# Input projection of a two-layer diffusion trunk: float32 products against three products of rounded high and low parts

## The chip, the cores and the metric

One core of a Trainium2 chip runs the whole step as one program. The metric is the device time of one execution in microseconds (us). Runs of one kernel agree to about 0.2%. The profile was taken of one execution, whose own time stands beside its span.

## What is computed

Two layers work on 128 context tokens and 512 latent tokens of width 1024, kept together as T = 640 columns. Each layer starts with a combined input projection; its outputs feed four mixers (a conformer convolution, a gated linear attention "GLA", a gated delta net "GDN", and a short gated convolution). Cut to what matters here:

```python
def _layer(x, mod, p, ffn, s0_gla, s0_gdn, latent):
    sh1, sc1, g1, sh2, sc2, g2 = jnp.split(mod, 6, axis=-1)
    m, st_gla, st_gdn = _mixer(x * (1 + sc1) + sh1, p, s0_gla, s0_gdn, latent)
    x = _layer_norm(ALPHA * x + g1 * m, p['ln1_g'], p['ln1_b'])
    ...

def _mixer(h, p, s0_gla, s0_gdn, latent):
    u = h @ p['w_in']                 # 1024 x 3372
    (a_val, a_gate, gq, gk, gv, gg, glr, dq, dk, dv, dgate, dbeta, ddec, sb, sc, sx) = jnp.split(u, idx, axis=-1)
    a = _dwconv(a_val * jax.nn.sigmoid(a_gate), p['conv_w']) + p['conv_b']      # 31 taps
    ...                               # GLA: decays from glr @ w_lr; GDN: 3-tap conv and SiLU on dq, dk, dv
    y_sc = sb * _dwconv(sc * sx, p['sc_conv_w'])                                # 3 taps
    return jnp.concatenate([a, y_gla, y_gdn, y_sc], axis=-1) @ p['w_out'], st_gla, st_gdn
```

All arrays are float32.

## The kernel before

**Layout.** Channels lie on the 128 partitions, tokens along the row: `x` and `h` are 8 row blocks (`k`) of 640 tokens. Weights stream through `ring`, six slots of 1408 columns; a block of the input projection fills 1024 of a slot, so its last 384 columns are free then. SyncE loads a block as soon as TensorE has counted the slot's last user in `ring_used`. Each stage is a block of five instruction streams, one per engine, in written order, with a barrier at its end. Every wait is on a semaphore.

**Ahead of the projection** (`small_weights`): in layer 0 x is transposed into place and the first modulation vectors are computed, while SyncE loads the blocks of `w_ada` and then the first six of `w_in`. In both layers VectorE (even row blocks, L558) and ScalarE (odd, L570) write the modulated trunk h = x·(1 + scale) + shift. In layer 0 GpSimd builds masks during the projection.

**The projection** (`project_in`) is a list of units for TensorE. 26 of them are tiles of 128 output channels, numbered 0 to 25 in this order: aval (0, 1), agate (2, 3), gq, gk, sb, sc, sx (4 to 13), dq, dk, dv (14 to 19), gv, gg, dgate (20 to 25). After tile 3 comes one narrow unit (44 channels, for the low-rank input and the GDN's gates, L679). Four low-rank units (L670) make the GLA's decays; they stand after tiles 9, 11, 13 and 15. A tile is 8 row blocks times two float32 matmuls of 512 and 128 columns (L688); the trace shows each of these as two passes. Four PSUM pairs take the units in turn.

**ScalarE** copies every finished unit out (L755), and for a low-rank unit runs a chain of Abs, Exp, Ln and Exp (L718 to L740) in turns with VectorE. From tile 20 on it applies one SiLU after each copy (L765), so that one is left behind the last.

**VectorE** first multiplies the gated conformer input (L780), then runs 62 steps of its convolution (L788, L792), which need tiles 0 to 3 alone. Then come its half of the four decay chains (L800 to L827), the short convolution for two channel groups (L836 to L844), and six three-tap convolutions for the GDN (L856, L859). It takes no part in the matrix products.

**The feed-forward stage** of layer 0 and the output projection already multiply in three products. Each weight block and each row is copied into a rounded high part (type fp32r, ScalarE, L2182) and a low part, value minus high (VectorE, L2215). `split_products` (L1845) then adds high·high, high·low and low·high, each in two halves of 320 columns. x itself is next read in `project_out`.

## Time and profile before

| | us |
|---|---|
| median of 3 runs (2906.22 to 2912.68) | 2909.59 |
| the profiled execution | 2909.43 |
| its span | 2907.6 |
| TensorE busy in the span | 2472.5 (85%) |
| VectorE, ScalarE, GpSimd busy | 958.7, 719.1, 297.3 |

The profile is read by stage: layer 0's projection lies from 58.7 to 300.3 us, layer 1's from 1281.7 to 1524.5, layer 0's feed-forward products from 777 to 1248. "Granted clock" is the share of TensorE's 2.4 GHz; it has two levels, and 0.50 is the lower, 1.2 GHz. Matmuls overlap their neighbours, so a mean duration is longer than the distance from one to the next. In brackets behind an instruction stands how long its engine was idle before it, and whom it waited for.

### The profile page before, as it was taken

To read this page: it belongs to the slowest core of one execution; us is meant where nothing else is said; L and a number is where in the kernel's file an instruction comes from. 1 tells how busy PE (TensorE), PEld (TensorE's weight loads), DVE (VectorE), ACT (ScalarE), POOL (GpSimd) and SP (SyncE) were. 2 spreads that over 40 slices of the span, in tenths; PEclk is the share of its full clock that TensorE was granted. 3 is DMA by queue.
4 is the path that set the end of the run, shared out by engine and by line. 5 is a ranking of instruction groups with operands and counts; after the bars stand their busy time and mean duration, and the time that the engine had idled before them with its cause. 6 is when DMAs were issued, how large, how long until landed. Compare 5 with 4: busy or idle time off the path is not lost. (4 is left out here: it accounts for less than half of the span.)

```text
span 2907.6 us, 48276 instructions
## 1 busy us (share of the span) xinstructions
PE 2472.5 (85%) x20678; PEld 2027.4 (70%) x20679; DVE 958.7 (33%) x1681; ACT 719.1 (25%) x1152; POOL 297.3 (10%) x458
## 2 busy tenths in 40 slices
PE   5999678997699999979995798857794999889981
PEld 4555468887599999945554787846793444889981
DVE  1623243543522222227323565421111000222125
ACT  1141241223422122131513323231111000222124
POOL 3300011110300000100000121111001000111003
PEclk8999888997899999989998898868897999999996
DMA  8122035581123123201220000215572232999872
GB/s 212 51 58 58 19 96 142 138 214 37 51 75 99 53 74 95 64 15 51 58 61 9 6 3 2 59 42 153 151 227 61 80 89 64 258 260 257 237 210 112
DMA packets 535314, 290.91 MB, mean 100 GB/s; under 512 B 22226, under 2 KB 528436, under 8 KB 535091
## 3 DMA queue, kind: packets, MB, share of 16 engines
q1 hardware_dynamic: 519280, 265.32, 33.8%
q0 software_dynamic: 15520, 22.11, 2.3%
q8 instruction: 189, 3.10, 0.5%
q14 instruction: 34, 0.28, 0.0%
q10 hardware_dynamic: 291, 0.10, 0.0%
HBM read 289.56 MB, written 29.36 MB: 110 GB/s over the span
## 5 line engine op out<-in xcount | busy, mean ns | idle before, releaser
L2436 PE MATMUL psum<-h_after,ring 128*128 128x128 f32 (+3 forms) x2816 | 481.8, 335 | 7.0 <-DVE h_after L2595 7.0
L2436 PEld LDWEIGHTS psum<-h_after,ring 128*128 128x128 f32 x2816 | 395.9, 195 | 93.4 <-issue 83.7
L688 PE MATMUL psum<-h_after,ring 128*128 128x512 f32 (+1 forms) x832 | 229.3, 438 | 15.4 <-PEq L515 15.4
L2452 PE MATMUL psum<-u_closing,ring 128*128 128x128 f32 (+3 forms) x1408 | 236.6, 330 | 0.0
L688 PE MATMUL psum<-h_first,ring 128*128 128x512 f32 (+1 forms) x832 | 228.1, 437 | 5.0 <-PEq L515 5.0
L2452 PEld LDWEIGHTS psum<-u_closing,ring 128*128 128x128 f32 x1408 | 193.6, 191 | 42.1 <-issue 41.9
L688 PEld LDWEIGHTS psum<-h_after,ring 128*128 128x128 f32 x832 | 127.3, 193 | 117.1 <-issue 116.6
L2601 DVE TENSOR_TENSOR u_closing<-work_closing,psum 128x640 f32<-128x640 f32 x88 | 72.3, 821 | 402.1 <-PE psum L2436 402.1
L688 PEld LDWEIGHTS psum<-h_first,ring 128*128 128x128 f32 x832 | 126.7, 192 | 106.0 <-issue 105.5
L1845 PE MATMUL psum<-ffn_trunk_high,ffn_weights_high 128*128 128x320 f32 x704 | 162.4, 312 | 17.2 <-DVE ffn_trunk_low L2220 17.1
L1845 PE MATMUL psum<-ffn_trunk_low,ffn_weights_high 128*128 128x320 f32 x704 | 161.2, 310 | 0.0
L1845 PE MATMUL psum<-ffn_trunk_high,ffn_weights_low 128*128 128x320 f32 x704 | 161.1, 310 | 0.0
L2521 ACT ACTIVATE work_closing<-psum 128x640 f32<-128x640 f32 x88 | 61.9, 703 | 383.9 <-PE psum L2436 383.9
L2182 ACT ACTIVATE ffn_weights_high<-ring 128x1024 fp32r<-128x1024 f32 (+1 forms) x60 | 69.1, 1151 | 346.6 <-PE psum L1845 346.3
L2215 DVE TENSOR_TENSOR ffn_weights_low<-ring,ffn_weights_high 128x1024 fp32r<-128x1024 f32 (+1 forms) x60 | 80.2, 1337 | 201.3 <-ACT ffn_weights_high L2182 201.2
L1845 PEld LDWEIGHTS psum<-ffn_trunk_high,ffn_weights_high 128*128 128x128 f32 x704 | 118.0, 189 | 19.4 <-issue 15.1
L1845 PEld LDWEIGHTS psum<-ffn_trunk_low,ffn_weights_high 128*128 128x128 f32 x704 | 118.6, 189 | 0.0
L1845 PEld LDWEIGHTS psum<-ffn_trunk_high,ffn_weights_low 128*128 128x128 f32 x704 | 118.5, 189 | 0.0
L2391 POOL DMA_INDIRECT results_by_expert<-u_closing,work_closing x40 | 39.5, 987 | 719.4 <-DVE u_closing L2609 709.7
L2421 PE MATMUL psum<-ident,u_closing 128*128 128x128 f32 x112 | 23.9, 398 | 97.5 <-issue 87.2
L2605 DVE COPY h_after<-psum 128x640 f32<-128x640 f32 x32 | 26.4, 825 | 208.9 <-PE psum L2452 208.9
L2421 PEld LDWEIGHTS psum<-ident,u_closing 128*128 128x128 f32 x112 | 21.2, 212 | 99.1 <-issue 99.1
(568 smaller groups left out, 3792.8 us busy)
## 6 DMA issues: line engine op xcount, KB each, us to landing
ring<-in_w_ada_dram SPq DMA_DIRECT2D x96, 512.0 KB, 7.1
ring<-in_moe_w_gate_dram SPq DMA_DIRECT2D x88, 512.0 KB, 4.8
ring<-in_moe_w_up_dram SPq DMA_DIRECT2D x88, 512.0 KB, 5.0
ring<-in_moe_w_down_dram SPq DMA_DIRECT2D x64, 704.0 KB, 7.0
ring<-in_w_in_dram SPq DMA_DIRECT2D x52, 512.0 KB, 3.8
ring<-in_ffn_w_gate_dram SPq DMA_DIRECT2D x22, 512.0 KB, 3.9
ring<-in_ffn_w_up_dram SPq DMA_DIRECT2D x22, 512.0 KB, 3.8
ring<-in_ffn_w_down_dram SPq DMA_DIRECT2D x16, 704.0 KB, 4.5
```

The source lines that it names most:

```text
L688: ins = nc.tensor.matmul(psum[0:m, n % 4, c0:c1], w[:, k, :], h[:, k, c0:c1], start=(k == 0), stop=(k == KD - 1))
L1845: ins = nc.tensor.matmul(result(pair)[:, b, :], w[:, k, :], halves(v[:, k, :])[:, b, :], start=(k == 0 and n == 0), stop=(k == k_tiles - 1 ...
L2182: nc.scalar.activation(wh[:, i % 2, 0:width(i)], ring[:, n % RING, 0:width(i)], ACT.Copy)\
L2215: nc.vector.tensor_tensor(wl[:, i % 2, 0:width(i)], ring[:, n % RING, 0:width(i)], wh[:, i % 2, 0:width(i)].bitcast(F32), ALU.subtract)\
L2391: pool.indirect_dma_start(sorted_out, bass.IndirectOffsetOnAxis(ap=slot_row[:, e, b:b + 1], axis=0), y_rows[:, b, :], None, bounds_check=2 ...
L2421: ins = nc.tensor.transpose(psum[:, pair_of(b), m * P:(m + 1) * P], x_slots[:, b, m * P:(m + 1) * P], ident[:])
L2436: ins = nc.tensor.matmul(psum[:, i % 4, c0:c1], w[:, k, :], h[:, k, c0:c1], start=(k == 0), stop=(k == KD - 1))
L2452: ins = nc.tensor.matmul(psum[:, m % 4, c0:c1], w[:, k, :], hidden[k][:, c0:c1], start=(k == 0), stop=(k == FT - 1))
L2521: nc.scalar.activation(tmp[:, f % 2, :], psum[:, (2 * f) % 4, 0:T], ACT.Silu)\
L2601: nc.vector.tensor_tensor(hidden[f], tmp[:, f % 2, :], psum[:, (2 * f + 1) % 4, 0:T], ALU.mult).then_inc(hid.sem, 1)
L2605: nc.vector.tensor_copy(h[:, m, :], psum[:, m % 4, 0:T]).then_inc(outputs_in[1].sem, 1)
```

## The change

Both operands of the projection are split in the way of the feed-forward stage, and a tile becomes 48 matmuls of 320 columns: 8 row blocks, three products, two halves, which lie at PSUM columns 192 to 512 and 512 to 832.

- The trunk's high part takes the memory of h, its low part the memory of **x**. x is stored to DRAM first, in two halves, by SyncE in `small_weights`; each low part waits for its half. SyncE loads x back at the start of the GLA stage, and `project_out` waits for that.
- The modulation moves from `small_weights` into the projection's block: three scratch rows of `tmp`, split row block by row block.
- A weight block is split in three pieces of 3, 3 and 2 row blocks (384, 384 and 256 columns). Four pairs of piece buffers lie in the free ends of the ring's slots, in `x_sum` and in 1.5 KB of new memory. The high copy of piece q waits until TensorE has used piece q − 4.
- ScalarE writes all high copies of tile i + 1 ahead of its copy of tile i, and single ones inside the decay chains. VectorE's subtractions are placed by hand (`lows_to`): 15 up to the conformer's gate, one after every second or third convolution step, three in each decay chain and up to three ahead of it, two after each short convolution, two (at the last, one) ahead of each three-tap convolution.
- The low-rank units move behind tiles 12, 14, 16 and 18. The first two SiLUs come after the copy of tile 24, the other four after that of tile 25.
- The narrow unit's weights are split too. The masks' scratch moves from `tmp` to `mix`. Some semaphores share names.

The pieces of the diff stand in the file's order: memory, `small_weights` (SyncE, VectorE), `project_in` (set-up, TensorE, ScalarE, VectorE), `gla`, `project_out`.

```diff
+        trunk_low = [nc.alloc_sbuf_tensor_at(f"in_trunk_low_{l}", [P, KD, T], F32R, offset=nc.sbuf_base - KD * T * 4)
+                     for l in range(DEPTH)]
+        x_spill = nc.dram_tensor("x_spill", (P, KD * T), F32).ap()
...
+        ring_parts = nc.alloc_sbuf_tensor_at("ring_parts", [P, RING, RW], F32R, offset=nc.sbuf_base - RING * RW * 4)
...
+        PIECE = 3
+        spare_parts = sb("spare_parts", [P, PIECE * P], F32R)
+
+        piece_high = [ring_parts[:, q, KD * P:RW] for q in range(3)] + [sum_parts[:, 0:PIECE * P]]
+        piece_low = [ring_parts[:, 3 + q, KD * P:RW] for q in range(3)] + [spare_parts[:]]
...
+                        sp.wait_ge(x_kept.sem, x_kept.at(TT))
+                    spill = x_spilled[l] = [sem(f"x_spilled_{g}", l) for g in range(2)]
+                    for g in range(2):
+                        sp.dma_start(x_spill[:, 4 * g * T:4 * (g + 1) * T],
+                                     x[:, 4 * g:4 * (g + 1), :].rearrange("p k t -> p (k t)"))\
+                            .then_inc(spill[g].sem, spill[g].up(16))
...
-                    if l == 0:
-                        dve.wait_ge(early.added.sem, early.added.at(early.groups))
-                    for k in range(0, KD, 2):
-                        for s, (t0, t1) in enumerate(SEQS):
-                            nc.vector.tensor_scalar(h[:, k, t0:t1], x[:, k, t0:t1], mod[:, KD + k, s:s + 1],
-                                                    mod[:, k, s:s + 1], ALU.mult, ALU.add)
...
+            FIRST_LOW = 12
...
+            AT = 512 - T // 2
+            halves_of_t = ((0, T // 2), (T // 2, T))
+
+            def block_used(q):
+
+                i, p = q // PIECES_PER, q % PIECES_PER
+                if p == PIECES_PER - 1:
+                    return ring_used.sem, ring_used.base + base + i + 1
+                return piece_used.sem, piece_used.at((PIECES_PER - 1) * i + p + 1)
...
-                if i >= 9 and i % 2 == 1 and (i - 9) // 2 < len(PAIRS):
-                    units.append(("low", (i - 9) // 2))
+                if i >= FIRST_LOW and i % 2 == 0 and (i - FIRST_LOW) // 2 < len(PAIRS):
+                    units.append(("low", (i - FIRST_LOW) // 2))
...
-                        m = in_tiles[i][3]
-                        block_landed(pe, base + i)
-                        w = ring_view((base + i) % RING, KD, m)
-                        for k in range(KD):
-                            for c0, c1 in SHORT:
-                                ins = nc.tensor.matmul(psum[0:m, n % 4, c0:c1], w[:, k, :], h[:, k, c0:c1],
-                                                       start=(k == 0), stop=(k == KD - 1))
+                        for q, (_, k0, k1) in enumerate(pieces):
+                            if pieces[q][0] != i:
+                                continue
+                            pe.wait_ge(w_low.sem, w_low.at(q + 1))
+                            wh, wl = (v[q % 4].rearrange("p (k n) -> p k n", n=P) for v in (piece_high, piece_low))
+                            for k in range(k0, k1):
+                                if i == 0:
+                                    pe.wait_ge(trunk_low_done.sem, trunk_low_done.at(k + 1))
+                                for p, (w, v) in enumerate(((wh, mh), (wh, ml), (wl, mh))):
+                                    for c0, c1 in halves_of_t:
+                                        ins = nc.tensor.matmul(psum[:, n % 4, AT + c0:AT + c1], w[:, k - k0, :], v[:, k, c0:c1],
+                                                               start=(k == 0 and p == 0), stop=(k == KD - 1 and p == 2))
+                            if k1 < KD:
+                                ins.then_inc(piece_used.sem, piece_used.up())
...
+                    def high(q):
+                        i, k0, k1 = pieces[q]
+                        block_landed(act, base + i)
+                        if q >= 4:
+                            act.wait_ge(*block_used(q - 4))
+                        nc.scalar.activation(piece_high[q % 4][:, 0:(k1 - k0) * P],
+                                             ring[:, (base + i) % RING, k0 * P:k1 * P], ACT.Copy)\
+                            .then_inc(w_high.sem, w_high.up())
+
+                    def highs_to(end):
+                        for q in range(w_high.n - w_high.base, min(end, len(pieces))):
+                            high(q)
+
+                    def trunk(k):
+                        if k % 2:
+                            if k >= 4:
+                                act.wait_ge(trunk_low_done.sem, trunk_low_done.at(k - 3))
+                            for s, (t0, t1) in enumerate(SEQS):
+                                ins = nc.scalar.activation(tmp[:, k % 3, t0:t1], x[:, k, t0:t1], ACT.Identity,
+                                                           scale=mod[:, KD + k, s:s + 1], bias=mod[:, k, s:s + 1])
+                            ins.then_inc(trunk_rows[1].sem, trunk_rows[1].up())
+                        act.wait_ge(trunk_rows[k % 2].sem, trunk_rows[k % 2].at(k // 2 + 1))
+                        nc.scalar.activation(mh[:, k, :], tmp[:, k % 3, :], ACT.Copy)\
+                            .then_inc(trunk_high_done.sem, trunk_high_done.up())
...
+                    highs_to(PIECES_PER)
+                    for k in range(KD):
+                        trunk(k)
...
+                            highs_to(ahead + 1)
...
+                        highs_to(PIECES_PER * (i + 2))
...
-                        if i >= count - 3 * J:
-
-                            act.wait_ge(taps.sem, taps.at(3 * (silu_next + 1)))
-                            for s, (a0, a1) in enumerate(SEQS):
-                                nc.scalar.activation(u[:, slot["dq"] + silu_next, a0:a1],
-                                                     taps_out[silu_next][:, a0 + s:a1 + s], ACT.Silu)
-                            silu_next += 1
+                        if i == count - 2:
+                            silu(0)
+                            silu(1)
+                            silu_next = 2
+                    while silu_next < 3 * J:
+                        silu(silu_next)
+                        silu_next += 1
...
+                    def low(q):
+                        i, k0, k1 = pieces[q]
+                        dve.wait_ge(w_high.sem, w_high.at(q + 1))
+                        nc.vector.tensor_tensor(piece_low[q % 4][:, 0:(k1 - k0) * P],
+                                                ring[:, (base + i) % RING, k0 * P:k1 * P],
+                                                piece_high[q % 4].bitcast(F32)[:, 0:(k1 - k0) * P], ALU.subtract)\
+                            .then_inc(w_low.sem, w_low.up())
+
+                    def lows_to(end):
+                        for q in range(w_low.n - w_low.base, min(end, len(pieces))):
+                            low(q)
+
+                    def low_trunk(k):
+                        dve.wait_ge(trunk_high_done.sem, trunk_high_done.at(k + 1))
+                        dve.wait_ge(spill[k // 4].sem, spill[k // 4].at(16))
+                        nc.vector.tensor_tensor(ml[:, k, :], tmp[:, k % 3, :], mh[:, k, :].bitcast(F32),
+                                                ALU.subtract).then_inc(trunk_low_done.sem, trunk_low_done.up())
+                    lows_to(1)
+                    for k in range(0, KD, 2):
+                        if k >= 4:
+                            dve.wait_ge(trunk_low_done.sem, trunk_low_done.at(k - 2))
+                        for s, (t0, t1) in enumerate(SEQS):
+                            ins = nc.vector.tensor_scalar(tmp[:, k % 3, t0:t1], x[:, k, t0:t1], mod[:, KD + k, s:s + 1],
+                                                          mod[:, k, s:s + 1], ALU.mult, ALU.add)
+                        ins.then_inc(trunk_rows[0].sem, trunk_rows[0].up())
+                        if k:
+                            low_trunk(k - 1)
+                        low_trunk(k)
+                    lows_to(PIECES_PER)
+                    low_trunk(KD - 1)
...
+                        lows_to(PIECES_PER * (units[gate_at][1] + 2))
...
+                            step = k * J + j
+                            if step % 5 in (1, 4):
+                                lows_to(min(w_low.n - w_low.base + 1, PIECES_PER * (FIRST_LOW + 2)))
...
+                        ahead = PIECES_PER * (FIRST_LOW + 2 * i + 2)
+                        lows_to(ahead)
...
+                        lows_to(ahead + 1)
...
                         dve.wait_ge(short_step.sem, short_step.n)
+                        lows_to(w_low.n - w_low.base + 2)
...
                     for i in range(3 * J):
+                        lows_to(w_low.n - w_low.base + 2)
...
+                    sp.dma_start(x[:].rearrange("p k t -> p (k t)"), x_spill[:, :]).then_inc(x_back[l].sem, x_back[l].up(16))
...
+                        act.wait_ge(x_back[l].sem, x_back[l].at(16))
```

SyncE, from the loads of `w_ada` to the GLA stage of layer 0, before (the BRANCH rows are ends and starts of stages):

```order
L281 DMA ring<-in_w_ada_dram 128x8x128 x10
L281 DMA ring<-in_w_in_dram 128x8x128 x6
L515 UNCONDITIONAL_BRANCH
L658 UNCONDITIONAL_BRANCH
L281 DMA ring<-in_w_in_dram 128x8x128 x20
L281 DMA ring<-in_w_ada_dram 128x8x128 x6
L657 UNCONDITIONAL_BRANCH
L984 UNCONDITIONAL_BRANCH
```

and after:

```order
L299 DMA ring<-in_w_ada_dram 128x8x128 x10
L299 DMA ring<-in_w_in_dram 128x8x128 x6
L542 DMA x_spill<-x 128x2560 x2
L534 UNCONDITIONAL_BRANCH
L690 UNCONDITIONAL_BRANCH
L299 DMA ring<-in_w_in_dram 128x8x128 x20
L299 DMA ring<-in_w_ada_dram 128x8x128 x6
L689 UNCONDITIONAL_BRANCH
L1015 UNCONDITIONAL_BRANCH
L1017 DMA x<-x_spill 128x5120
```

The two stores stand behind all sixteen loads of the stage; the load of x is the first in the GLA stage.

VectorE at the conformer's gate and convolution in layer 0, before (work is the scratch of the convolution):

```order
L780 TENSOR_TENSOR work_first<-u_first 128x128
L780 TENSOR_TENSOR work_first<-u_first 128x512
L788 TENSOR_SCALAR work_first<-work_first,pb,pa 128x655 x2
L792 SCALAR_TENSOR_TENSOR work_first<-work_first,pb 128x655 x60
L800 TENSOR_SCALAR work_first<-work_first 128x640
```

and the same place after, up to the eighth of 60 steps (ring_parts, sum_parts and spare_parts are piece buffers):

```order
L894 TENSOR_TENSOR work_first<-u_first 128x128
L894 TENSOR_TENSOR work_first<-u_first 128x512
L902 TENSOR_SCALAR work_first<-work_first,pb,pa 128x655 x2
L856 TENSOR_TENSOR spare_parts<-ring,sum_parts 128x384
L906 SCALAR_TENSOR_TENSOR work_first<-work_first,pb 128x655 x3
L856 TENSOR_TENSOR ring_parts<-ring,ring_parts 128x384
L906 SCALAR_TENSOR_TENSOR work_first<-work_first,pb 128x655 x2
L856 TENSOR_TENSOR ring_parts<-ring,ring_parts 128x256
L906 SCALAR_TENSOR_TENSOR work_first<-work_first,pb 128x655 x3
```

The block of 60 is cut into groups of two and three, with a subtraction in each cut.

VectorE from the last decay chain to the short convolution in layer 0, before:

```order
L815 SCALAR_TENSOR_TENSOR u_first<-u_first,work_first 128x640
L822 TENSOR_TENSOR work_first<-work_first 128x640
L826 TENSOR_TENSOR mix_first<-mix_first,u_first 128x640
L827 TENSOR_TENSOR u_first<-u_first,work_first 128x640
L836 TENSOR_TENSOR u_first<-u_first 128x128
L836 TENSOR_TENSOR u_first<-u_first 128x512
L856 TENSOR_SCALAR mix_first<-u_first,pa 128x641
L859 SCALAR_TENSOR_TENSOR mix_first<-u_first,pa,mix_first 128x641 x2
L844 TENSOR_TENSOR mix_first<-mix_first,u_first 128x128
L844 TENSOR_TENSOR mix_first<-mix_first,u_first 128x512
```

and after:

```order
L943 TENSOR_TENSOR work_first<-work_first 128x640
L856 TENSOR_TENSOR ring_parts<-ring,ring_parts 128x256
L948 TENSOR_TENSOR mix_first<-mix_first,u_first 128x640
L949 TENSOR_TENSOR u_first<-u_first,work_first 128x640
L958 TENSOR_TENSOR u_first<-u_first 128x128
L958 TENSOR_TENSOR u_first<-u_first 128x512
L981 TENSOR_SCALAR mix_first<-u_first,pa 128x641
L984 SCALAR_TENSOR_TENSOR mix_first<-u_first,pa,mix_first 128x641 x2
L966 TENSOR_TENSOR mix_first<-mix_first,u_first 128x128
L966 TENSOR_TENSOR mix_first<-mix_first,u_first 128x512
L856 TENSOR_TENSOR spare_parts<-ring,sum_parts 128x384
L856 TENSOR_TENSOR ring_parts<-ring,ring_parts 128x384
```

The subtraction of 256 columns is the last piece of tile 20; the next two, of tile 21, stand behind the first short convolution.

## Rows read from the trace of the kernel before

**Rows 1.** Groups by line: engine, operation, tiles, count | busy us, mean ns | idle

```profile
L688 PE MATMUL psum<-h_first,ring 128*128 128x512 f32 (+1 forms) x832 | 228.1, 437 | 5.0 <-PEq L515 5.0
...
L792 DVE SCALAR_TENSOR_TENSOR work_first<-work_first,pb 128x655 f32<-128x655 f32 x60 | 48.8, 888 | 0.0
```

**Rows 2.** Timeline of TensorE, layer 0's last low-rank unit: start us, us, engine

```profile
212.19 1.34 PE L670 MATMUL psum<-u_first,w_lr 32*128 32x512 f32 x4
213.46 86.80 PE L688 MATMUL psum<-h_first,ring 128*128 128x512 f32 x320
```

**Rows 3.** Busy by stretch: us, PE, PEld, DVE, ACT, POOL busy, granted clock, DMA share, GB/s

```profile
100.00:150.00 50.00, 50.00 (x185) 27.34 (x184) 47.54 (x59) 4.96 (x8) 4.30 (x6) 1.00 0.19 50
150.00:200.00 50.00, 50.00 (x182) 27.59 (x181) 13.25 (x16) 25.35 (x34) 0.00 (x0) 1.00 0.21 56
...
850.00:938.00 88.00, 88.00 (x602) 88.00 (x601) 24.44 (x24) 20.41 (x24) 0.00 (x0) 1.00 0.32 93
...
1293.34:1524.48 231.14, 231.10 (x848) 127.13 (x846) 97.47 (x126) 59.20 (x92) 0.00 (x0) 1.00 0.21 57
```

**Rows 4.** Timeline of ScalarE in layer 0: copies of tiles 0 and 25, last SiLU

```profile
69.16 0.70 ACT L755 ACTIVATE u_first<-psum 128x640 f32<-128x640 f32 x1 [10.78 <-PE psum L688]
...
300.29 0.70 ACT L755 ACTIVATE u_first<-psum 128x640 f32<-128x640 f32 x1 [7.23 <-PE psum L688]
300.89 0.82 ACT L765 ACTIVATE u_first<-u_first 128x128 f32<-128x128 f32 x2
```

**Rows 5.** Timeline of the feed-forward products: high copies, low parts

```profile
853.95 1.07 ACT L2182 ACTIVATE ffn_weights_high<-ring 128x1024 fp32r<-128x1024 f32 x1 [5.38 <-PE psum L1845]
...
855.05 1.23 DVE L2215 TENSOR_TENSOR ffn_weights_low<-ring,ffn_weights_high 128x1024 fp32r<-128x1024 f32 x1 [0.27 <-ACT ffn_weights_high L2182]
...
856.20 0.82 DVE L2245 TENSOR_TENSOR ffn_hidden_low<-ffn_hidden_rows,ffn_hidden_high 128x640 fp32r<-128x640 f32 x1
...
860.99 1.07 ACT L2182 ACTIVATE ffn_weights_high<-ring 128x1024 fp32r<-128x1024 f32 x1 [5.35 <-PE psum L1845]
```

**Rows 6.** Timeline of VectorE, layer 0's projection; last row: layer 1's modulation

```profile
98.71 48.83 DVE L792 SCALAR_TENSOR_TENSOR work_first<-work_first,pb 128x655 f32<-128x655 f32 x60
...
224.31 0.82 DVE L826 TENSOR_TENSOR mix_first<-mix_first,u_first 128x640 f32<-128x640 f32 x1 [0.80 <-ACT mix_first L740]
...
225.79 0.89 DVE L836 TENSOR_TENSOR u_first<-u_first 128x128 f32<-128x128 f32 x2
...
230.07 0.89 DVE L836 TENSOR_TENSOR u_first<-u_first 128x128 f32<-128x128 f32 x2
...
234.96 1.81 DVE L859 SCALAR_TENSOR_TENSOR u_first<-u_first,pa 128x641 f32<-128x641 f32 x2
...
1276.96 2.94 DVE L558 TENSOR_SCALAR h_after<-x,mod 128x128 f32<-128x128 f32 x8 [1.80 <-PEq L1783]
```

**Rows 7.** Timeline of TensorE: first products behind the projection, layers 0 and 1

```profile
303.51 4.06 PE L900 MATMUL psum<-work_first,mean_g 128*128 128x512 f32 x8 [3.26 <-PEq L657]
...
1527.70 2.44 PE L900 MATMUL psum<-work_after,mean_g 128*128 128x512 f32 x8 [3.26 <-PEq L657]
```

**Rows 8.** Busy by stretch: a stretch of the start, tile 0 of either layer

```profile
36.00:40.00 4.00, 3.45 (x40) 2.81 (x39) 0.17 (x1) 0.37 (x1) 0.00 (x0) 0.50 1.20 290
...
58.68:69.16 10.48, 10.48 (x33) 5.81 (x34) 0.00 (x0) 0.00 (x1) 8.54 (x60) 0.85 0.01 3
...
1281.70:1293.34 11.64, 11.64 (x33) 6.42 (x34) 0.00 (x0) 0.00 (x0) 1.09 (x30) 0.76 0.01 1
```

**Rows 9.** Transfers: two stretches; stores at the end: KB, us to landing; GB/s by 0.45 us

```profile
50.00:55.00 5.00, 3.68 (x20) 3.49 (x16) 1.41 (x6) 1.68 (x3) 0.00 (x0) 0.50 1.15 288
55.00:60.00 5.00, 1.32 (x2) 0.83 (x3) 1.86 (x5) 3.38 (x7) 1.23 (x31) 0.50 0.63 161
...
out_ys_dram<-u_closing SPq DMA_DIRECT2D x4, 512.0 KB, 2.6
...
GB/s 0 0 0 346 382 419 18 0 0 0 36 391 419 319 0 0 0 0 0 0 0 0 0 0 419 400 410 373 410 310 27 0 0 0 0 0 0 0 0 0
```

## What I expect, and why

> **What bounds the kernel now.** I read the page's costliest groups first. The input projection's float32 products hold one of the top groups for each layer, 228.1 us of TensorE in layer 0 [rows 1]. The TensorE timeline shows them as one run, with the narrow unit and four short low-rank units in it, the last of which the rows show [rows 2]. The table by stage says what limits that run: TensorE is busy 50.00 of 50 us at full granted clock, while VectorE has 47.54 us where it works hardest and ScalarE 25.35 where it does [rows 3]. So the run is TensorE-bound, and what TensorE saves shows in the end time as long as the other two keep supplying it. From the copy of tile 0 to the copy of tile 25 it lasts 300.29 − 69.16 = 231.13 us in layer 0 [rows 4], and 231.14 in layer 1 [rows 3]. Less four low-rank units of 213.46 − 212.19 = 1.27 us each [rows 2] that is 226.05 us for 26 units (25 tiles and the narrow one): 8.69 us each.
>
> **Term A, the products.** A unit becomes 8 row blocks × 3 products × 2 halves = 48 matmuls of 320 columns. The feed-forward stage of this kernel runs just such units: two successive high copies, each released by a unit's end, stand 860.99 − 853.95 = 7.04 us apart [rows 5], at clock 1.00 [rows 3]. 26 × 7.04 = 183.0 against 226.05: 43.0 us less per layer, **86.0** in all. The four low-rank units keep columns and passes: no change.
>
> **Term B, the supply in the run.** Per tile the change adds three high copies on ScalarE and three subtractions on VectorE. From 0.82 us for 640 and 1.23 for 1024 columns [rows 5], a subtraction of 384 columns is about 0.55, of 256 about 0.41: 1.5 us per tile. ScalarE's copies (1.07 for 1024 columns [rows 5], with two more starts) come to about 1.3 per tile. Both fit beside 7.04 us, so what counts is the order in which VectorE gets to them. Four piece buffers let it be at most four pieces, some 9 us, ahead.
>
> *The conformer convolution.* 60 steps take 48.83 us [rows 6], 0.814 each; the change puts 25 subtractions among them. ScalarE issues tile 5's first high copy only after the narrow unit's copies, which end 7.04 + 1.45 us after tile 3's end; its subtraction is done at about +9.6. TensorE wants it at +14.1 (narrow unit and tile 4). From there a tile costs VectorE 7.5 × 0.814 + 1.5 = 7.6 us and TensorE 7.04: the lead of 4.5 us is spent after eight tiles, just where the 1.27 us of the first low-rank unit give some back. I take no wait.
>
> *The decay chains.* The last chain ends, where the short convolution starts, 225.79 − 213.46 = 12.3 us after its low-rank unit [rows 2, 6]. One more high copy lies in it (0.4 to 0.5); the other added operations fall into idle time of VectorE that is already there, 0.80 us at the least [rows 6]. So it ends 14.1 us after tile 18's end (1.27 + 12.3 + 0.5), with tile 20 supplied and nothing of tile 21. Next on VectorE, ahead of tile 21's first subtraction, stands the whole first short convolution: 230.07 − 225.79 = 4.28 us [rows 6]. The subtraction is done at 14.1 + 4.28 + 0.55 = 18.9. TensorE arrives at 1.27 + 2 × 7.04 = 15.4. It idles **3.5 us** there. Behind that, two subtractions and a three-tap convolution (1.81 us for two of its taps [rows 6], 2.4 in all) come to 3.4 us per two pieces, against 4.7 of TensorE: no further wait.
>
> What an idle time of that length does to the clock shows at the end of the projection: after the same gap of 3.26 us eight equal products took 4.06 us in layer 0 and 2.44 in layer 1 [rows 7]. So 0 to 1.8 us; I take 0.9. Term B: 4.4 per layer, **−8.8**.
>
> **Term C, the first tile.** Before, all of x is modulated ahead of tile 0, half of it by VectorE in 2.94 us [rows 6]; then tile 0 starts cold: 10.48 us in layer 0, 11.64 in layer 1 [rows 8], against 8.69. Now modulation lies inside tile 0, and the first low part overwrites x, so it waits until the first half of x (1,280 KB) has landed in DRAM. In layer 0 SyncE issues that behind the last weights: the transfer queue is busy at 288 GB/s until about 57.8 us (161 of 288 in the slice from 55) [rows 9]. A 512 KB store took 2.6 us to land and the stores moved at up to 419 GB/s, some 400 [rows 9], which leaves 1.3 us fixed; half of x then takes 3.3 + 1.3 = 4.6 us (5.8 at the weights' rate). It lands at 62.4 in layer 0, and in layer 1, where modulation starts at 1276.96 [rows 6] and the transfers lie idle, at 1281.6. The second half needs 3.3 more and isn't late.
>
> [...]
>
> After the landing VectorE runs seven low parts (0.82) and three modulated blocks (2.94 / 4 = 0.74 [rows 6]) before it writes the second piece of tile 0's weights: 5.7 + 2.2 + 0.55, with some waits for ScalarE 9.0 us. Only then can TensorE do row blocks 3 to 7: 5 × 0.88 = 4.4, plus about 1.8 for a cold clock (10.48 − 8.69; bounds 0 and 11.64 − 8.69 = 3.0). Tile 0 ends 15.2 us after the landing: 77.6 in layer 0 (69.16 before), 1296.8 in layer 1 (1293.34). **−8.4 and −3.5**.
>
> **Term D, the tail.** Before, one pair of Silu activations follows the last copy; now four pairs do. Three more at 0.82 [rows 4]: **−2.5** per layer. Their convolutions are long done: the last subtraction can follow the second piece of tile 24, and 2.4 us later the last taps are ready, about 5 us ahead of TensorE's end.
>
> **At nothing:** reading x back (2,560 KB, 8 us by the rates above) in the stage behind, where the transfers lie nearly idle and x is wanted only in the output projection; the moved scratch of the masks; the renamed semaphores.
>
> **Sum,** against the profiled execution's own 2909.4 us (span 2907.6; median of the runs 2909.6): 2909.4 − 86.0 + 8.8 + 11.9 + 5.0 = **2849.1**.
>
> **Rivals.**
> 1. *No waits at all.* VectorE's chain is shorter than I worked out and the first tile warms up in the idle of its start: B falls away (8.8), 1.8 of C per layer too. 2849.1 − 8.8 − 3.6 = 2836.7. For it: layer 1's warm 2.44 [rows 7]. Against: the short convolution stands whole ahead of the subtraction.
> 2. *VectorE becomes the bound of the convolution stretch.* A subtraction between two steps breaks their overlap: a step costs its own 0.888 [rows 1] and each handover 0.1. A tile then costs 7.5 × 0.888 + 1.5 + 0.3 = 8.5; eight tiles lose 11.4 and 5.8 are covered: 5.6 us, 1.8 of clock, and some 2 us that the tightly packed decay chains pass on. 9.4 × 2 gives 2868.
> 3. *Slower.* TensorE waits a little for each piece, and the clock stays at 1.2 GHz while it does. Then a unit takes 14.08 us, not 7.04: over the nine tiles beside the convolution 63 us per layer, 2849 + 127 = 2976. It decides from 60.3 / 2 / 7.04 = 4.3 units per layer on. For it: between 36 and 40 us TensorE was busy 3.45 of 4.00 us and the clock stood at 0.50 [rows 8]. [...] Against: at 14.08 us a tile VectorE, at 7.6 to 8.5, is soon ahead, the waits end, and unbroken work holds 1.00 from tile 1 on, whatever tile 0 had [rows 3, 8].
> 4. *No change,* gains and waits even: 2909. Nothing but the sum of several errors leads there.
>
> **Chances.** Forecast 65%, rival 1 14%, rival 2 14%, rival 3 5%, rival 4 2%. The likeliest is 2849.1. With the bounds of the store and the clock, 2836 to 2872 takes in the first three. Faster by over 0.2% (5.8 us, about what a measurement here can tell) 93%, within it 2%, slower 5%.
>
> **What would show it.** In the new profile: tile-to-tile copies 7.04 us apart; one gap of TensorE of some 3.5 us ahead of tile 21; tile 0's copy at 77 to 78 us; the stage behind starting 28 us earlier in layer 0 and another 33 in layer 1. Wrong would be: regular gaps at clock 0.5 from tile 5 to 13 (rivals 2, 3), a half of x that lands after 66 us, or tiles more than 7.2 us apart where TensorE never waits.

## The result, and the profile after

| | before | after |
|---|---|---|
| median, us (range) | 2907.90 (2906.20 to 2912.68) | 2883.96 (2875.32 to 2888.07) |
| the profiled execution | 2909.43 | 2888.07 |
| its span | 2907.6 | 2886.3 |

The ratio is 0.9916, interval 0.9889 to 0.9944: some 24 us won, where 60 were forecast. 2849.1 was too low and 2884 lies outside the range of 2836 to 2872. Three later batches of eleven runs of the kernel before spread over 16 to 25 us, 0.6 to 0.9%, so the 0.2% given at the start for runs of one kernel is too small.

The projection itself did what was expected. ScalarE's copies of the tiles in layer 0, from the timeline of the changed kernel (start us, us, engine, line, op, tiles, idle before); they answer to [rows 4]:

```profile
77.97 0.71 ACT L833 ACTIVATE u_first<-psum 128x640 f32<-128x640 f32 x1 [1.27 <-PE psum L727]
84.99 0.70 ACT L833 ACTIVATE u_first<-psum 128x640 f32<-128x640 f32 x1 [1.27 <-PE psum L727]
...
231.18 0.70 ACT L833 ACTIVATE u_first<-psum 128x640 f32<-128x640 f32 x1 [1.27 <-PE psum L727]
...
243.24 0.71 ACT L833 ACTIVATE u_first<-psum 128x640 f32<-128x640 f32 x1 [1.27 <-PE psum L727]
...
271.30 0.70 ACT L833 ACTIVATE u_first<-psum 128x640 f32<-128x640 f32 x1 [3.46 <-PE psum L727]
271.90 2.97 ACT L783 ACTIVATE u_first<-u_first 128x128 f32<-128x128 f32 x8
```

Tile 0 is copied at 77.97 us, the next tile 7.02 us later, and between tiles 20 and 21 lie 12.06. Tile 25 comes at 271.30 us, where it was 300.29. TensorE's two waits in that run, and its first products behind the projection in both layers (for [rows 7]):

```profile
71.74 0.88 PE L727 MATMUL psum<-in_trunk_high_first,ring_parts 128*128 128x320 f32 x2 [3.33 <-DVE ring_parts L856]
...
234.41 0.53 PE L727 MATMUL psum<-in_trunk_high_first,sum_parts 128*128 128x320 f32 x2 [3.26 <-DVE spare_parts L856]
...
276.67 4.09 PE L1030 MATMUL psum<-work_first,mean_g 128*128 128x512 f32 x8 [5.41 <-PEq L689]
...
1464.43 4.13 PE L1030 MATMUL psum<-work_after,mean_g 128*128 128x512 f32 x8 [5.41 <-PEq L689]
```

And VectorE where the first low part waits for the landing of x, and at the first short convolution (for [rows 6]):

```profile
62.25 0.87 DVE L868 TENSOR_TENSOR in_trunk_low<-work_first,in_trunk_high_first 128x640 fp32r<-128x640 f32 x1 [3.95 <-DMA x_spill<-x]
...
232.77 0.89 DVE L966 TENSOR_TENSOR mix_first<-mix_first,u_first 128x128 f32<-128x128 f32 x2
233.70 0.56 DVE L856 TENSOR_TENSOR spare_parts<-ring,sum_parts 128x384 fp32r<-128x384 f32 x1
```

The stage behind began 303.51 − 276.67 = 26.8 us earlier in layer 0 (28 forecast) and 1527.70 − 1464.43 = 63.3 earlier in layer 1 (28 and 33 forecast). Up to there the forecast of 60.3 had come true. So the loss lies later, and the place to look is where the difference between the two timelines shrinks again. It is one stage: the mixture of experts at the end of layer 1 (`mixture`), which the diff doesn't touch.

There TensorE runs a loop over eight experts. For each it loads how many tokens the expert has and picks, through a tree of branches, the code of one of eleven widths; each width has its own copy of the whole turn. Here the widths are 192, 192, 640, 128, 128, 128, 160, 128. A turn begins with transposes. These are the starts of the stage, of the last five turns, and of the step behind the loop, in the kernel before:

```profile
1970.38 5.97 PE L2470 MATMUL psum<-ident,x 128*128 128x128 f32 x40 [24.94 <-PEq L1988]
...
2478.09 1.96 PE L2421 MATMUL psum<-ident,u_closing 128*128 128x128 f32 x8 [8.64 <-issue]
2547.00 1.97 PE L2421 MATMUL psum<-ident,u_closing 128*128 128x128 f32 x8 [3.49 <-DVE u_closing L2609]
2615.54 1.96 PE L2421 MATMUL psum<-ident,u_closing 128*128 128x128 f32 x8 [3.42 <-DVE u_closing L2609]
2683.95 3.27 PE L2421 MATMUL psum<-ident,u_closing 128*128 128x128 f32 x16 [3.42 <-DVE u_closing L2609]
2772.16 1.96 PE L2421 MATMUL psum<-ident,u_closing 128*128 128x128 f32 x8 [9.99 <-issue]
2840.67 5.25 PE L2497 MATMUL psum<-ident,mod 128*128 128x128 f32 x32 [3.33 <-DVE u_closing L2609]
```

and in the changed kernel, the second turn of width 192 among them:

```profile
1907.90 6.34 PE L2601 MATMUL psum<-ident,x 128*128 128x128 f32 x40 [24.97 <-PEq L2119]
...
2043.63 0.90 PE L2552 MATMUL psum<-ident,u_closing 128*128 128x128 f32 x3 [18.84 <-issue]
2046.56 3.04 PE L2552 MATMUL psum<-ident,u_closing 128*128 128x128 f32 x13 [2.04 <-issue]
...
2422.24 0.47 PE L2552 MATMUL psum<-ident,u_closing 128*128 128x128 f32 x1 [8.81 <-issue]
2424.20 1.75 PE L2552 MATMUL psum<-ident,u_closing 128*128 128x128 f32 x7 [1.49 <-issue]
2500.91 0.47 PE L2552 MATMUL psum<-ident,u_closing 128*128 128x128 f32 x1 [11.87 <-issue]
2503.01 1.76 PE L2552 MATMUL psum<-ident,u_closing 128*128 128x128 f32 x7 [1.62 <-issue]
2578.64 0.47 PE L2552 MATMUL psum<-ident,u_closing 128*128 128x128 f32 x1 [10.94 <-issue]
...
2657.07 3.67 PE L2552 MATMUL psum<-ident,u_closing 128*128 128x128 f32 x16 [11.24 <-issue]
...
2819.57 5.42 PE L2628 MATMUL psum<-ident,mod 128*128 128x128 f32 x32 [3.70 <-DVE u_closing L2740]
```

Three things differ. Three turns that followed within 3.5 us of another engine's work now follow 11 to 12 us of idle time that ends with "issue": nothing that the profile shows was waited for. Six of the eight turns stand still once more, for 1.5 to 2 us, behind one or three of their transposes. And the stage, from the transposes of x to the step behind the loop, lasts 2819.57 − 1907.90 = 911.7 us, not 2840.67 − 1970.38 = 870.3. The stage began 62.5 us earlier and ended 21.1 earlier: all that is missing was lost here. Of the 41.4 us, 22.5 are idle time ahead of turns and 10.3 the six stalls; 8.3 more is TensorE's busy time for the same products, 769.1 us against 760.8, at a granted clock of 0.91 against 0.93.

The queue that brings the engines their instructions tells what the engine stood for. Its line on the page of before, and of the changed kernel (packets, MB, share):

```profile
q8 instruction: 189, 3.10, 0.5%
```

```profile
q8 instruction: 222, 3.64, 0.6%
```

A packet is 3.64 MB / 222 = 16.4 KB. In the two turns from 2546.9 to 2683 us the kernel before has none of them; the changed kernel has 18 in the two from 2500.8 to 2657 (the queue's line in that window):

```profile
q8 instruction: 18, 0.29, 0.9%
```

The Trainium skill, in "Runtime: NRT & Kernel Launch", section "Instruction fetch mechanics", says that an engine's instructions come in blocks of 16 KiB, 256 instructions, prefetched in sequence, and that a taken branch out of the two blocks held makes the engine wait for a fetch. The size agrees with the 16.4 KB, and the places with the next paragraph. That two blocks are held does not agree: the two turns of the kernel before run through five (next paragraph) and took no packet.

**Counting places.** A place is one instruction of TensorE in the built program (labels left out). The changed kernel's two stalls inside turns, after three transposes of width 192 and after one of width 128, lie 2304 = 9 × 256 places apart, as two boundaries between fetches of 256 places would. From them every other place can be put into its fetch. The trace of the changed kernel bears this out. Ahead of the mixture, in straight code, TensorE stood still seven times for 0.83 to 1.78 us with "issue" as the end (all in layer 0's gated delta net, 391 to 572 us). Counted back from the loop in TensorE's records, all seven stand within one record of a boundary (five shorter ones in layer 1, 0.74 to 0.76 us and all on one line, do not). The loop's first instruction and the end of the turn of 128 are 1139 places apart. Before, the loop begins 48 places behind a boundary: 48 + 1139 = 1187, five fetches. The change lengthened the code ahead by 1728 matmuls and weight loads and 6 waits: 1734, as the records of the two traces differ too, or 198 beyond whole fetches. Now the loop begins 10 ahead of a boundary and the turn spans six.

### The profile page after: what moved, and what is told of

Same layout as the page of the kernel before. It is cut to its first block and busy times, and to the rows that moved or that the text cites. A ratio compares the mean times of both kernels' runs of the same rounds, so it can differ in the third digit from the quotient of the medians.

```text
span 2886.3 us, 50528 instructions
## 1 busy us (share of the span) xinstructions
PE 2396.4 (83%) x21542; PEld 2154.1 (75%) x21543; DVE 1042.7 (36%) x1855; ACT 797.7 (28%) x1326; POOL 299.1 (10%) x458
## 3 DMA queue, kind: packets, MB, share of 16 engines
q8 instruction: 222, 3.64, 0.6%
## 5 line engine op out<-in xcount | busy, mean ns | idle before, releaser
L2567 PEld LDWEIGHTS psum<-h_after,ring 128*128 128x128 f32 x2816 | 400.6, 197 | 93.5 <-issue 83.7
L727 PE MATMUL psum<-in_trunk_low,ring_parts 128*128 128x320 f32 x628 | 145.0, 312 | 0.0
L727 PE MATMUL psum<-n_trunk_high_after,ring_parts 128*128 128x320 f32 x628 | 124.6, 315 | 19.1 <-DVE in_trunk_low L868 16.2
L727 PE MATMUL psum<-in_trunk_high_first,ring_parts 128*128 128x320 f32 x628 | 124.8, 315 | 13.0 <-DVE in_trunk_low L868 9.7
L727 PEld LDWEIGHTS psum<-n_trunk_high_after,ring_parts 128*128 128x128 f32 x628 | 101.4, 193 | 20.4 <-issue 16.4
L727 PEld LDWEIGHTS psum<-in_trunk_high_first,ring_parts 128*128 128x128 f32 x628 | 101.4, 193 | 14.4 <-issue 9.8
```

The source lines that it names most:

```text
L727: ins = nc.tensor.matmul(psum[:, n % 4, AT + c0:AT + c1], w[:, k - k0, :], v[:, k, c0:c1], start=(k == 0 and p == 0), stop=(k == KD - 1 an ...
L2567: ins = nc.tensor.matmul(psum[:, i % 4, c0:c1], w[:, k, :], h[:, k, c0:c1], start=(k == 0), stop=(k == KD - 1))
```

## The experiments

Theory 1: the place of the mixture's code. With one fetch more, the loop's start, the turn and the loop's end no longer all stay at hand until the next turn. Theory 2: something else of the change (the spill, the ring's tails, the semaphores) reaches into the mixture. Theory 3: chance.

**Moving the code alone.** Added instructions that only wait on a semaphore already set, in TensorE's first block; an instruction holds two such waits, so 128 waits are 64 instructions:

```
  pe.wait_ge(consts.sem, consts.at(consts.n))
+ for _ in range(128):
+     pe.wait_ge(consts.sem, consts.at(consts.n))
  pe.wait_ge(stage_in.sem, stage_in.at(stage_in.n))
```

> The changed kernel with 64 instructions put into TensorE's program at its start, where TensorE waits for its first transfer until 15.4 us: each only waits on a semaphore that is already set, so they cost nothing there, and only move TensorE's later code by 64 places. Theory 1 (place of the code): the change made TensorE's program longer by 1728 matmul and weight-load records and a few waits, and the mixture's loop, whose code runs again for each expert, now lies so that the code of an expert of width 128 no longer stays at hand until the next; it is fetched again (7 to 10 fetches of 16 KB in each turn from 2422 us on, where the kernel before had none in two). Counted in places, the loop's first instruction stands 10 ahead of a boundary between two fetches; moved by 64 it stands 54 behind one, the turn of width 128 then spans five fetches in place of six, and two turns of the row 128, 128, 128, 160 again start with no fetch. Expected: the turns that start at 2501, 2579 and 2657 us lose 10.9, 10.9 and 11.2 us of idle time less 3.4 us each of another wait that shows then, and the stalls of 1.5 to 2.0 us behind the first transposes go: the 41 us that the mixture lost come back, a profile near 2845 us and a ratio to the kernel before near 0.978. Theory 2 (the loss comes from the moved data, the semaphores or the spill): 2884 us. Theory 3 (chance from run to run): between, and not alike in all runs.

Measured 2859.83 us (2839.03 to 2866.25), ratio 0.9808 (0.9776 to 0.9841). Turns and the step behind the loop, in its timeline:

```profile
1920.21 6.36 PE L2603 MATMUL psum<-ident,x 128*128 128x128 f32 x40 [24.93 <-PEq L2121]
...
2494.51 1.97 PE L2554 MATMUL psum<-ident,u_closing 128*128 128x128 f32 x8 [3.42 <-DVE u_closing L2742]
2562.90 1.96 PE L2554 MATMUL psum<-ident,u_closing 128*128 128x128 f32 x8 [3.42 <-DVE u_closing L2742]
2631.24 3.67 PE L2554 MATMUL psum<-ident,u_closing 128*128 128x128 f32 x16 [3.42 <-DVE u_closing L2742]
...
2791.02 5.38 PE L2630 MATMUL psum<-ident,mod 128*128 128x128 f32 x32 [3.33 <-DVE u_closing L2742]
```

The idle times are those of the kernel before, the stalls inside the turns are gone, and the stage lasts 870.8 us: 40.9 of the 41.4 are back. The total is 15 us above what I had expected, and most of that lies ahead of the mixture, which begins 12.3 us later than in the changed kernel. The waits weren't free: the first product starts at 17.45 us, not 15.41. The rest lies between the two projections: from the copy of layer 0's tile 25 to layer 1's first product it took 990.5 us, in the changed kernel 980.4. There a stretch of the gated delta net ran at a lower clock in this execution, 0.85 from 560 to 650 us against 0.95, behind a stall of 1.84 us at another fetch boundary, on L1623, and equal products took 1.97 us, not 1.10. That the stall caused it is not shown: in the five kernels with 32 added instructions below, whose TensorE program is the same up to the mixture, the same way took from 973.2 to 992.8 us. The row of the changed kernel, then those of this one:

```profile
579.82 1.10 PE L1657 MATMUL psum<-u_first 128*128 128x64 f32 x8
```

```profile
576.02 0.34 PE L1623 MATMUL psum<-u_first 64*64 64x64 f32 x5 [1.84 <-issue]
...
582.31 1.97 PE L1659 MATMUL psum<-u_first 128*128 128x64 f32 x8
```

The control, with 192:

> The same with 192 such instructions. Theory 1: the loop's first instruction then stands 182 places behind a boundary, and with the 1139 places up to the end of the turn of width 128 it spans six fetches, as in the changed kernel: nothing is won, 2884 us (2875 to 2890), and each later turn again starts behind 8 to 12 us of idle time. The stalls inside a turn, behind the first transposes, move elsewhere. Theory 2: 2884 us too. If the added instructions themselves sped the kernel up, by whatever else, this would be as fast as with 64.

2884.21 us (2877.19 to 2894.40), ratio 0.9905 (0.9872 to 0.9938): no gain. Turns of 128 in its timeline:

```profile
2512.25 1.96 PE L2554 MATMUL psum<-ident,u_closing 128*128 128x128 f32 x8 [11.41 <-issue]
2589.05 1.97 PE L2554 MATMUL psum<-ident,u_closing 128*128 128x128 f32 x8 [10.62 <-issue]
```

The idle times ahead of the turns stay, 117.1 us in all against 120.0 in the changed kernel. The stalls behind the first transposes are gone (10.3 us), and TensorE's products take 762.5 us, not 769.1, so the stage lasts 891.6 us. Most of that gain of 20 us is paid back at the start, where 192 added instructions hold the first product until 31.25 us: (31.25 − 17.45) / 128 = 0.108 us each. So the rows of the turns speak for theory 1; that the total is the 2884 expected is luck.

The same in the kernel before, with none of the change in it:

> The kernel before with 198 such instructions, which is, less whole fetches of 256, how far the change itself moved the mixture's code. Nothing of the change is in it. Theory 1: the mixture's loop lies as in the changed kernel, so the mixture loses what it lost there, 41 us, with the fetches and the idle times at the same turns: about 2949 us (2940 to 2955). Theory 2: the loss belongs to the change, so nothing happens here: 2908 us. Theory 3: no steady loss.

2962.13 us (2949.04 to 2971.57), ratio 1.0168 (1.0143 to 1.0192). Turns of 128 in its timeline:

```profile
2582.14 0.47 PE L2423 MATMUL psum<-ident,u_closing 128*128 128x128 f32 x1 [11.19 <-issue]
2584.26 1.75 PE L2423 MATMUL psum<-ident,u_closing 128*128 128x128 f32 x7 [1.65 <-issue]
2660.72 0.47 PE L2423 MATMUL psum<-ident,u_closing 128*128 128x128 f32 x1 [10.80 <-issue]
```

These are the changed kernel's rows, with the second stall behind the first transpose, and the stage lasts 915.2 us, 44.9 more than before. Of the other 17.3 us that its profiled execution lost, 16.7 lie at the start (first product at 32.08 us), the price of the waits, which puts the median above my range. Theory 2 falls here.

The edge:

> The changed kernel with 140 such instructions: the loop's first instruction stands 130 places behind a boundary, and 130 and 1139 are 1269 of the 1280 places of five fetches. Theory 1: still five fetches, so it is as fast as with 64, near 2845 us; that the gain holds up to here and is gone with 192 would put the edge where the count puts it. Theory 2: 2884 us.

2870.61 us (2867.30 to 2873.53), ratio 0.9863 (0.9836 to 0.9890). The stage lasts 873.1 us with no stall ahead of the three turns, as the count says; 10.3 us go to the waits at the start (first product at 25.68); without these it would be 2860, and with 64, less their 2.0, 2858. Both are above my 2845: between the two projections the profiled executions took 992.4 and 990.5 us, near the upper end of the 973.2 to 992.8 given above.

Theory 3 has nothing left either: in all profiled executions with this tree of branches, those below too, the stage up to the step behind the loop lasts 870.0 to 873.1 us with five fetches (seven kernels) and 891.6 to 915.2 with six (three).

**A free amount, and the two waits of the projection.** With 64 waits, 32 instructions:

> The changed kernel with 32 of the added instructions. 64 of them put off TensorE's first product from 15.41 to 17.45 us, 192 to 31.25, which is 0.108 us each, so 32 end by 14.0 us and stay under the first transfer. The loop's first instruction stands 22 places behind a boundary between fetches: five fetches for the turn of width 128. Theory 1: from the mixture's first transposes to the spreading of its last rows 871 us, as in the kernel before (870.3) and with 64 added (870.8), against 911.7 in the changed kernel; about 2848 us (2838 to 2862). Theory 2: 2884 us.

2844.27 us (2832.61 to 2854.63), ratio 0.9791 (0.9762 to 0.9819). The stage lasts 870.0 us and the first product starts at 15.11. This is the change as I had costed it: 2849.1 / 2909.4 is 0.9793. So close an agreement is partly luck, since runs of this kernel differ by 22 us.

The wait in tile 0, on VectorE:

```
  if k:
      low_trunk(k - 1)
+ else:
+     lows_to(PIECES_PER)
  low_trunk(k)
- lows_to(PIECES_PER)      # behind the loop
```

> pad32 and one line moved: VectorE writes the low parts of the second and third piece of the first tile right behind the first row's values, while it would stand 3.95 us (layer 0) or 1.52 us (layer 1) waiting for the residual's landing, and no longer after the seventh row. My account: TensorE's idle time of 3.33 us (2.9 in layer 1) ahead of the second piece goes, the copy of tile 0 starts at 74.3 us in place of 77.97, and as much earlier in layer 1; 6 to 7 us in all. Rival: the two subtractions (0.96 us) only delay the low part of the first rows, and TensorE waits as long for these: no change of the copy's start.

One execution, 2842.22 us, which says little beside runs that differ by 20. The rows decide: the copy of tile 0, in pad32 and here:

```profile
77.65 0.71 ACT L835 ACTIVATE u_first<-psum 128x640 f32<-128x640 f32 x1 [1.28 <-PE psum L729]
```

```profile
73.53 0.71 ACT L835 ACTIVATE u_first<-psum 128x640 f32<-128x640 f32 x1 [0.57 <-PE psum L729]
```

4.1 us earlier; in layer 1 tile 0 takes 1263.28 − 1253.00 = 10.28 us from its first product, in pad32 1258.25 − 1244.22 = 14.03. Of TensorE's wait of 3.47 us in pad32, 1.0 stays as two shorter ones (0.76 and 0.23); in layer 1 2.85 become 0.47. So most of the wait does not move elsewhere.

The wait ahead of tile 21, on VectorE:

```
  dve.wait_ge(copied.sem, group_copied("sx", J - 1))
+ lows_to(w_low.n - w_low.base + 3)
  for j in range(J):
```

> pad32 and one line added: ahead of the first short convolution VectorE writes the low parts of the next three pieces, of which the first two high parts are ready by 229.4 us, before the convolution starts. My account: the 3.3 us that TensorE waits ahead of tile 21 in each layer go, and with them the products at the lower clock behind that wait; the copies of tiles 20 and 21 (231.18 and 243.24 us in the changed kernel) come 7.0 to 7.5 us apart in place of 12.06: 4.6 to 5.0 us in each layer. Rival: the convolutions now end 1.5 us later and the next pieces' subtractions, or the third high part that waits for a free place, stop TensorE at tile 22: the wait moves and less than 2 us are won.

One execution, 2833.06 us. The copies of tiles 20, 21 and 25:

```profile
230.79 0.71 ACT L835 ACTIVATE u_first<-psum 128x640 f32<-128x640 f32 x1 [1.27 <-PE psum L729]
237.82 0.71 ACT L835 ACTIVATE u_first<-psum 128x640 f32<-128x640 f32 x1 [1.27 <-PE psum L729]
...
265.88 0.70 ACT L835 ACTIVATE u_first<-psum 128x640 f32<-128x640 f32 x1 [3.46 <-PE psum L729]
```

7.03 us apart in place of 12.06, and 5.1 us of it (270.99 in pad32) are still there at tile 25. Both:

> pad32 with both moves. My account: the sum of the two, 15 to 17 us less than pad32: about 2832 us (2820 to 2845), ratio to the kernel before near 0.973. If either wait only moves, 2838 to 2848.

2832.49 us (2820.56 to 2840.65), ratio 0.9737 (0.9711 to 0.9763), 11.8 below pad32 by the medians, less than the 15 to 17 expected. By the rows the run up to tile 25 is 270.99 − 262.02 = 9.0 us shorter in layer 0 and 8.8 in layer 1. The medians hold the stages between the projections as well, which neither move touches and which take 973.2 us in pad32's profiled execution and 992.8 here.

**What a branch costs.** If fetches are the price, fewer jumps should pay, in the same turns:

```
- NARROW_WIDTHS = 7
+ NARROW_WIDTHS = 0
```

> pad32_both with the choice of a turn's width on TensorE cut in halves at every step (NARROW_WIDTHS 0 in place of 7): fewer taken branches to code that lies elsewhere, the same turns. A turn of width 192 then takes one such branch in place of two behind the loop's start, that of 640 four in place of six, those of 128 and 160 as before; the turn of 128 still spans five fetches. My account: a taken branch to code that is not at hand costs 4.3 to 5.5 us, worked out from the changed kernel's rows: 34.40 us ahead of the turn of 640 with eight of them (to the loop's end, to its start, six in the choice), 18.84 ahead of the second turn of 192 with four, 10.94 ahead of a turn of 128 with two. Four branches fewer in all (one in each of two turns of 192, two in that of 640): 17 to 22 us less than pad32_both, the idle time ahead of the turn of 640 near 25 us in place of 33.0, ahead of the second of 192 near 14 in place of 19.0; about 2814 us (2800 to 2825). Rival: the idle time is that of the transfers (so many fetches for so many instructions passed), which the same turns need as before: under 5 us.

2811.65 us (2801.73 to 2822.93), ratio 0.9679 (0.9647 to 0.9711), the fastest of all, 20.8 below pad32_both by the medians. The second turn of 192 and that of 640 in pad32_both, then here:

```profile
2032.93 3.67 PE L2556 MATMUL psum<-ident,u_closing 128*128 128x128 f32 x16 [18.96 <-issue]
2160.33 5.36 PE L2556 MATMUL psum<-ident,u_closing 128*128 128x128 f32 x32 [33.02 <-issue]
```

```profile
2013.10 3.39 PE L2556 MATMUL psum<-ident,u_closing 128*128 128x128 f32 x16 [13.89 <-issue]
2124.38 5.84 PE L2556 MATMUL psum<-ident,u_closing 128*128 128x128 f32 x32 [18.86 <-issue]
```

With the first turn (13.13 to 8.33 us) the four branches saved 24.0 us: 4.8 and 5.1 each in the turns of 192, 7.1 in that of 640, more than my 4.3 to 5.5. The instruction queue gives a more even price. Ahead of these three turns it brought 3, 7 and 13 packets in pad32_both and 1, 5 and 7 here, ten fewer, as on the two pages:

```profile
q8 instruction: 196, 3.21, 0.5%
```

```profile
q8 instruction: 186, 3.05, 0.5%
```

That is 24.0 / 10 = 2.4 us for each packet, and 2.4 to 2.5 in each of the three turns. So the saving follows the packets that a branch calls for; that a branch has a price of its own is not shown. The stage lasts 842.8 us, 30.1 less. The other 6 are the products of the turns of 192 and 160: they took 260.3 us, not 267.4, at a clock of 0.98, not 0.94 to 0.96, while the idle time ahead of the last turn grew by 1.0 us. What raised the clock there is open; in the other kernels with five fetches the same turn of 160 took about 78.3 or 81.0 us.

## Why the prediction was wrong

By its own steps, changed kernel against forecast:

| step | forecast | measured |
|---|---|---|
| A, distance of units | 7.04 us | 7.02 |
| B, tile 21 | 3.5 wait + 0.9 clock | 3.26 + 1.8 (12.06 − 7.04 − 3.26) |
| B, convolution stretch | no wait | none |
| C, landing of half of x, layer 0 | 62.4 us | 62.25 |
| C, copy of tile 0, layer 0 | 77.6 us | 77.97 |
| D, tail | 2.5 us a layer | 5.41 − 3.26 = 2.15 |
| start of the mixture | 60.3 us earlier | 62.5 |
| the mixture | as before | 41.4 us longer |

- **A and B right**, but for 0.6 us at tile 21: the wait was 0.2 us shorter and the clock 0.9 dearer than forecast. Some products behind that wait ran at the lower level, 0.73 us for a pair where others take 0.46. Rivals 2 and 3 didn't occur. In the stretch from 125 to 175 us, where VectorE works hardest ([rows 3] for before), TensorE is busy throughout at clock 1.00:

```profile
125.00:175.00 50.00, 50.00 (x339) 49.20 (x338) 44.40 (x65) 18.09 (x33) 0.00 (x0) 1.00 0.28 74
```

- **C right in layer 0.** In layer 1 modulation began 1276.96 − 1248.41 = 28.55 us earlier and tile 0 was copied 1293.34 − 1265.73 = 27.61 earlier: 0.9 us lost, not 3.5. I had put the store at the start of modulation, but SyncE issued it at 1246.14 us, so the first low part came at 1250.73 us, 2.3 before my landing.
- **D right** but for 0.35 us. It left out the clock: after the longer idle time the first eight products of the stage behind took 4.13 us in layer 1, where they had taken 2.44.
- **Up to the mixture the sum held**, 62.5 us against 60.3, but some of that is luck: the stages between the projections alone differ by 20 us from execution to execution (973.2 to 992.8).
- **The step that failed is "At nothing", and with it the sum.** The sum took every stage behind the projection to last as before. My list of costs there had the transfer back, the scratch and the semaphores, but not the added instructions themselves: 864 matmuls and as many weight loads make TensorE's program longer, and the one loop of TensorE's program came to lie across a boundary more. That was worth 41 us: two thirds of the gain. The runs with 64, 140 and 32 added instructions show it by giving it back, those with 192 and with 198 (in the kernel before) by leaving it lost, or losing it anew.
- **No rival covered it.** Each of them lay within the projection. The profile of before had the sign: "issue" ended 87.2 us of TensorE's idle time ahead of the mixture's transposes, 8.6 to 36.6 us at a time, while three turns had none. That contrast was the reason to ask on what it depends.

That the code's place causes the loss is shown. That the limit is eight fetches held is only argued: the loop's five or six, one for its end, and one ahead of each would make eight or nine, and 2048 instructions for TensorE is what the Trainium skill gives in "Runtime: NRT & Kernel Launch", section "Instruction fetch mechanics", beside the two blocks that the runs contradict. No run here tells apart what is held from what is fetched ahead.

## What to carry to other kernels

A longer program has a price that no stage of the diff shows: where a kernel loops over code with branches, count how many blocks of instructions one pass touches, and look for idle time that ends with "issue" and for packets in the instruction queue. Before judging a change that adds instructions, move the code by a few dozen places and measure again; a gain or a loss may be the place's and not the change's. Where an engine splits operands for another, put each small piece ahead of the long operation or wait that would hold it.

## What the runs showed of the hardware

- A fetch of instructions is a packet of 16.4 KB, 256 instructions: in straight code of the changed kernel, seven idle times that end with "issue" stood within one record of a multiple of 256.
- Ahead of turns whose code was not at hand, each packet less saved TensorE 2.4 to 2.5 us, and each taken branch less two or three packets, 4.8 to 7.1 us. The core's transfers moved 89 GB/s or less in these idle times.
- Code is at hand again without a fetch if little enough was passed since: two passes of a loop over some 1150 instructions in six blocks took no packet at all; with seven blocks, nine packets each.
- Running straight over a boundary behind a branch cost another 1.4 to 2.1 us in the mixture. In straight code it cost more than 0.8 us at seven of some 130 boundaries of the changed kernel, 1.78 at most.
- An instruction of TensorE that only waits on a semaphore already set took 0.108 us.
- A stall of 1.84 us for a fetch was followed by products at 1.97 us in place of 1.10, the lower clock; that the stall caused it is not shown.
